# Reordering the softmax bookkeeping of paged decode attention between TensorE and VectorE

### What is the reference?

```python
def expand_kv(latent, w_ukv, k_nope_norm):
    kv = (latent @ w_ukv).reshape(latent.shape[:-1] + (MLA_HEADS, QK_NOPE + V_HEAD))
    return rms_norm(kv[..., :QK_NOPE], k_nope_norm), kv[..., QK_NOPE:]

def attend(q_nope, q_pe, k_nope, k_pe, v, mask):
    s = (jnp.einsum('...qhd,...khd->...hqk', q_nope, k_nope)
         + jnp.einsum('...qhr,...kr->...hqk', q_pe, k_pe)).astype(jnp.float32) * ATTN_SCALE
    p = jax.nn.softmax(jnp.where(mask, s, NEG_INF), axis=-1).astype(v.dtype)
    return jnp.einsum('...hqk,...khd->...qhd', p, v)

def mla_sample(...):
    ...
    def one(args):
        pages, qn, qp, lat_new, kp_new = args
        lat = jnp.concatenate([cache_lat[layer, pages].reshape(past, KV_LORA), lat_new], axis=0)
        kp = jnp.concatenate([cache_kpe[layer, pages].reshape(past, QK_ROPE), kp_new], axis=0)
        k_nope, v = expand_kv(lat, w_ukv, k_nope_norm)
        return attend(qn, qp, k_nope, kp, v, mask)
```

### What does the change do?

The two halves of `finished_scores` change places: pages 8 to 15 come first, at page 4, and pages 0 to 7 at page 5. TensorE's wait at page 8 asks for the first of them only, and its wait ahead of the sums now asks for both. The sums, the normalisation, the transpose and the copy of the sequence b-3 each move one page later in the loop. Behind the last sequence, VectorE does the scores and the maximum of the last sequence ahead of the normalisation, and TensorE the transpose and the spread of the maximum earlier among the gates.

```diff
@@ -931,7 +931,7 @@
             if p == 0 and not (isinstance(b, int) and b < 2):
                 pe.wait_ge(s_sub.sem, s_sub.at(l, b - 1))
             if p == NPG // 2 and not (isinstance(b, int) and b == 0):
-                pe.wait_ge(s_rot.sem, s_rot.at(l, b * 2))
+                pe.wait_ge(s_rot.sem, s_rot.at(l, b * 2 - 1))
             if not first_pages(b, p):
                 pe.wait_ge(pk_s.sem, pk_s.at(l, b * NPG + (p - 1)))
             r0 = HT * (p % (NPG // 2))
@@ -999,10 +999,10 @@
                     page_values(l, b - 2, 0)
                 if values and p >= 3:
                     page_values(l, b - 2, p - 2)
-                if older and p == 6:
-                    pe.wait_ge(s_rot.sem, s_rot.at(l, b * 2 - 1))
+                if older and p == 7:
+                    pe.wait_ge(s_rot.sem, s_rot.at(l, b * 2))
                     seq_sums(l, b - 3, 5 - par)
-                if older and p == 9:
+                if older and p == 10:
                     seq_transpose(l, b - 3, 5 - par)
                 if older and p == 11:
                     pe.wait_ge(s_done.sem, s_done.at(l, b - 2))
@@ -1051,12 +1051,12 @@
             quarter(b - 1, 0)
             seq_transpose(l, b - 2, 4)
             gate(l, 0, 2)
+            seq_max(l, b, 1)
             quarter(b - 1, 1)
+            seq_spread(l, b, 1)
             gate(l, 0, 3)
-            seq_max(l, b, 1)
             quarter(b - 1, 2)
             gate(l, 0, 4)
-            seq_spread(l, b, 1)
             quarter(b - 1, 3)
             gate(l, 0, 5)
             seq_sums(l, b - 1, 4)
@@ -1948,14 +1948,14 @@
                 V.tensor_reduce(kss[:, par, p, :], ksqp[:, s, :].rearrange("p (h c) -> p h c", h=H), AX.X, ALU.add).then_inc(pk_ss.sem, 1)
                 if older and p == 1:
                     copy_values(l, b - 3)
+                if older and p == 8:
+                    normalise(l, b - 3, 5 - par)
+                if older and p == 10:
+                    keep(l, b - 3, 5 - par)
                 if tail and p in (4, 5):
-                    finished_scores(l, b - 1, 1 - par, p == 5)
-                if older and p == 7:
-                    normalise(l, b - 3, 5 - par)
+                    finished_scores(l, b - 1, 1 - par, p == 4)
                 if tail and p == 7:
                     halves_max(l, b - 1, 1 - par)
-                if older and p == 9:
-                    keep(l, b - 3, 5 - par)
                 if tail and p == 9:
                     page_max(l, b - 1, 1 - par)
                 if tail and p == 11:
@@ -1999,14 +1999,14 @@
             b = NB - 1
             copy_values(l, b - 2)
             split(l, U_D + 2)
-            normalise(l, b - 2, 4)
+            finished_scores(l, b, 1, True)
             finished_scores(l, b, 1, False)
-            finished_scores(l, b, 1, True)
             split(l, U_D + 3)
-            keep(l, b - 2, 4)
             halves_max(l, b, 1)
             page_max(l, b, 1)
+            normalise(l, b - 2, 4)
             split(l, U_D + 4)
+            keep(l, b - 2, 4)
             row_max(l, b, 1)
             split(l, U_D + 5)
             shift(l, b, 1)
```

### What did one profiled run look like?

The page is one execution under the profiler, slowest core; times in us unless marked ns, Lnnn a source line. Parts: engine busy times, 40 slices in busy tenths (PEclk is TensorE's granted clock), DMA queues, the critical chain, the costliest instruction groups (busy, mean ns, idle before and its releaser), DMA issues.

```text
span 1784.8 us, 34846 instructions
## 1 busy us (share of the span) xinstructions
PE 1634.4 (92%) x10972; PEld 1558.4 (87%) x10972; DVE 1035.5 (58%) x1557; ACT 956.1 (54%) x1664; POOL 439.3 (25%) x515
## 2 busy tenths in 40 slices
PE   7956899999999989999989478999999999899998
PEld 6845799999999989999978367999999999899998
DVE  5553577877735555554374635677776446555533
ACT  5674577767643444443355845766776444443431
POOL 1022136666650000000000221466666300000000
PEclk9977899999999999999999779999999999999999
DMA  6321144454354434444443112454443545344443
GB/s 220 118 69 51 45 131 149 149 155 150 100 178 131 154 116 146 152 150 145 141 148 121 52 48 63 138 153 150 149 152 116 159 135 157 111 144 150 152 149 104
DMA packets 113797, 232.06 MB, mean 130 GB/s; under 512 B 12801, under 2 KB 78402, under 8 KB 113410
## 3 DMA queue, kind: packets, MB, share of 16 engines
q1 hardware_dynamic: 111458, 222.94, 40.1%
q0 software_dynamic: 2208, 7.51, 1.2%
HBM read 227.93 MB, written 2.46 MB: 129 GB/s over the span
## 4 chain that ended last, share of the span: by engine, by line
PE 70%; DVE 8%; ACT 8%; issue 6%; DVEq 4%; ACTq 2%; POOLq 1%; DMA 1%; POOL 0%; SPq 0%
PE PS L705 44%; PE PS L943 16%; ACT L1170 2%; DVE sraw L1889 1%; PE PS L730 1%; ACT ksqp L1170 1%; DVEq L1890 1%; PE PS L938 1%; PE PS L976 1%; ACTq L1174 1%; PE PS L977 1%; ACT lt_hi L1170 1%; DVEq L1693 1%; DVE mx L1912 1%; DVEq L1601 1%
## 5 line engine op out<-in xcount | busy, mean ns | idle before, releaser
L1607 DVE TENSOR_TENSOR w_lo<-raw,w_hi 128x1024 fp32r<-128x1024 f32 x258 | 317.0, 1229 | 285.9 <-ACT w_hi L1170 272.9
L705 PE MATMUL PS<-h_hi,w_hi 128*128 128x320 f32 x1360 | 430.8, 317 | 31.5 <-DVE h_lo L1610 20.8
L705 PE MATMUL PS<-h_lo,w_hi 128*128 128x320 f32 x1360 | 425.4, 313 | 0.0
L705 PE MATMUL PS<-h_hi,w_lo 128*128 128x320 f32 x1360 | 425.1, 313 | 0.0
L1170 ACT ACTIVATE w_hi<-raw 128x1024 fp32r<-128x1024 f32 x258 | 272.0, 1055 | 161.8 <-PE PS L705 140.4
L705 PEld LDWEIGHTS PS<-h_hi,w_hi 128*128 128x128 f32 x1360 | 259.7, 191 | 40.7 <-issue 24.1
L705 PEld LDWEIGHTS PS<-h_lo,w_hi 128*128 128x128 f32 x1360 | 260.1, 191 | 0.5
L705 PEld LDWEIGHTS PS<-h_hi,w_lo 128*128 128x128 f32 x1360 | 259.9, 191 | 0.0
L943 PE MATMUL PS<-comb_hi,lt_hi 128*128 128x288 f32 x1024 | 240.7, 316 | 0.0
L1170 ACT ACTIVATE ksqp<-PS 128x512 f32<-128x512 f32 x256 | 152.4, 595 | 156.7 <-PE PS L943 155.1
L1948 DVE TENSOR_REDUCE kss<-ksqp 128x8 f32<-128x512 f32 x256 | 172.4, 680 | 105.3 <-ACT ksqp L1170 102.8
(11 more groups left out here) (294 smaller groups left out, 2696.4 us busy)
## 6 DMA issues: line engine op xcount, KB each, us to landing
raw<-in_stream SPq DMA_DIRECT2D x258, 512.0 KB, 3.6
tpage<-in_tcache SPq DMA_DIRECT2D x256, 192.0 KB, 2.4
rrow<-in_rcache SPq DMA_DIRECT2D x256, 128.0 KB, 2.6
x<-in_xT SPq DMA_DIRECT2D x2, 640.0 KB, 5.4
sbias<-in_sbias POOLq DMA_DIRECT2D x2, 640.0 KB, 6.2
out_yT<-x SPq DMA_DIRECT2D x1, 1280.0 KB, 4.5
const<-in_consts SPq DMA_DIRECT2D x1, 1088.0 KB
wgate<-in_wgate POOLq DMA_DIRECT2D x2, 512.0 KB, 3.7
```

The source lines that it names most:

```text
L705: done = mm(out, w[:, slot, c], a, start=first and n == 0 and m == 0, stop=last and n == len(pairs) - 1 and m == 2)
L1607: V.tensor_tensor(w_lo[:, s, :], raw[:, s, :], f(w_hi[:, s, :]), ALU.subtract).then_inc(lo_done.sem, 1)
```

### How long did it take before?

| | |
|---|---|
| time, median of 3 runs | 1786.13 us (1785.8 to 1786.48) |
| time of the profiled execution | 1786.48 us |
| its span in the profile | 1784.8 us |
| PE (TensorE) busy | 1634.4 us, 92% |
| DVE (VectorE) busy | 1035.5 us, 58% |
| ACT (ScalarE) busy | 956.1 us, 54% |
| POOL (GpSimd) busy | 439.3 us, 25% |
| chain that ended last | PE 70%, DVE 8%, ACT 8%, issue 6%, DVEq 4% |

### What happened to the run time?

The kernel now needs 0.86% more time.

| | before | changed |
|---|---|---|
| time, median of 4 runs each | 1786.31 us | 1801.04 us (1800.81 to 1805.01) |
| ratio to before | | 1.0086 (95% interval 1.0068 to 1.0103) |
| time of the profiled execution | 1786.48 us | 1804.05 us |
| its span | 1784.8 us | 1802.5 us |
| PE busy | 1634.4 us | 1641.7 us |

What follows compares the result with a forecast made beforehand. The prediction took TensorE to set the pace, with short waits for VectorE. Two layers of 3.2 us behind the pages plus 1 us in the page loop made 7.4 us, hence 1793.5 us, range 1788.5 to 1798.0 us.

Steps and rivals of the forecast that it cites:

- TensorE waits about 4.7 us in each layer for the normalisation: Behind the pages: normalisation ends at about 488.9, TensorE reaches the transpose needing it at 484.21; about 4.7 us a layer.
- the earlier maximum and spread give back the wait of 1.32 us at the next sums, and perhaps 0.4 us of smaller waits: Behind the pages: moving these steps earlier can return part, the 1.32 us wait and perhaps 0.4 us more.
- 3.0 to 3.5 us a layer: Behind the pages: loss left from the 4.7 us normalisation wait after what the earlier maximum and spread give back.
- the page loop costs about 1 us in all: Page loop: new copy wait less the absorbed spread wait, net 0 to 0.3 us in five sequences of two layers.
- a new wait of about 0.6 us: Page loop: copy behind page 10's reduction ends at about 431.0, TensorE asks just ahead of the maximum's transpose at 430.48.
- the swapped halves bring nothing, as page 8 waits for the low part of the next page block: Page loop: rotary banks release earlier, but page 8's 0.49 us wait ends with the low-part subtraction; no gain.

### Why was the prediction wrong on the size, and right on the direction and the places?

**Main cause of the result.** Behind the last sequence, VectorE does the normalisation of an older sequence behind the score halves, a weight split and the page maximum. TensorE's program asks for it before it may go on with the gates, and stands still for 5.9 us in each layer. With the normalisation and its copy put back on VectorE, and all else left as changed, the kernel took 1791.9 us, where the whole change took 1801.04 us, and 1803.07 us in a second measurement. The stage behind the pages tells what it is worth: 169.2 us in each layer before and 175.5 us after, 6.3 us more; with the normalisation put back 169.7 us in the layer where the clock stayed up, and 171.2 us in the other. The smaller part of the loss, 2.3 to 2.5 us in each layer, arises in the page loop.

**Step "TensorE waits about 4.7 us in each layer for the normalisation": right in place, too short by 1.2 us.** The forecast took VectorE's work in its new order with the durations that each piece had before. In the changed trace the first product of the score halves took 1.69 us instead of 0.88, the second 0.99 instead of 0.69 and the maximum of the halves 1.49 instead of 1.25, together 1.35 us more; the normalisation's own product took 0.78 instead of 1.04. The two places in the trace before, the normalisation and the first product:

```profile
481.17 1.04 DVE L1930 TENSOR_SCALAR olat<-olat,linv 128x256 f32<-128x256 f32 x1
482.13 0.88 DVE L1889 TENSOR_TENSOR sraw<-sraw,kss 128x512 f32<-128x512 f32 x1
```

While the first product ran in the changed kernel, GpSimd ran a subtraction of the page rows over two thirds of it:

```profile
482.52 1.61 POOL L659 TENSOR_TENSOR r_lo<-rrow,r_hi 128x512 fp32r<-128x512 f32 x1 [3.50 <-ACT r_hi L1170]
```

In the kernel before, the normalisation stood in that place. In the whole trace of the changed kernel, 13 of the 32 products of this kind took 1.56 us or more, and each of them had this subtraction beside it for over 1.0 us; the other 19 took at most 1.00 us and had it for 0.52 us at most. That GpSimd is what slows VectorE is a reading of these overlaps; it was not tested by itself.

**Step "the earlier maximum and spread give back the wait of 1.32 us at the next sums, and perhaps 0.4 us of smaller waits": right on the sums, nothing beyond.** The waits at these sums, 1.3 us in the first layer and 1.0 us in the second, went. No other wait behind the pages became shorter. With the normalisation put back they went as well, but TensorE waited 1.16 us for the maximum and 0.34 us for its spread in their place.

**The first step that failed: the sum "3.0 to 3.5 us a layer" behind the pages held no term for TensorE's clock.** The idle stretch brought the granted clock down from 1.00 to 0.50. Behind it the transposes' four matmuls took 0.85 us and the gate 4.86 us, each from its first matmul to the next group's, where they had taken 0.36 and 3.60 us. With 36 unused matmuls put in the place of the idle time, and VectorE's normalisation as late as in the changed kernel, the clock stayed at 1.00, the gate took 3.60 us, and the stage took 173.9 us instead of 175.5: 1.6 us a layer are the clock's. A second pair of traces gave 2.0 and 2.8 us. The page "TensorE: Matmul & The Clock Gate" of the Trainium skill, section "What's actually happening", says that the throttled state is the default and that activity releases the throttle; the trace agrees, with 0.50 behind 5.9 us of idle and 1.00 with filler in it. So one layer behind the pages is 5.9 us of wait, plus 1.6 us of low clock, less about 1.2 us that came back at the sums: 6.3 us, as measured.

**The second step that failed: "the page loop costs about 1 us in all". It named the right wait and gave it the wrong size.** With the page loop's part alone the kernel took 1790.79 us beside 1785.36 us, and the loop took 2.5 us more in each layer, in four of the five sequences that were counted. The forecast said that TensorE gets a new wait of about 0.6 us, ahead of the transpose of the maximum, for the output copy of an older sequence, and that the wait of 0.55 us at the spread of the maximum absorbs it. The changed trace shows the copy where it was forecast, and an idle time of 0.53 us ahead of the transpose. But this wait cost more than its idle time: in the trace before, the next page's first matmul started 0.02 us after the transpose (at 430.48), in the stream; after the wait it started 0.40 us after it.

```profile
430.50 0.28 PE L938 MATMUL PS<-q,lt_hi 128*128 x1
```

The page behind it starts 1.1 us later in the sequence, 0.6 us are taken back at the spread, and 0.45 to 0.76 us stay in each of four sequences, 2.3 us a layer. Why the next page follows only after 0.40 us is not shown, and it is not the price of every wait: behind the spread the next page started 0.33 us later with the wait of 0.55 us, and 0.36 us later without it.

**Step "the swapped halves bring nothing, as page 8 waits for the low part of the next page block": right.** With the swap alone the kernel took 1784.8 us beside 1785.36 us, ratio 0.9999 (0.9984 to 1.0013). The semaphore that was released earlier was not the last one that page 8 waited for: it still started 0.29 us after the low part ended. In that kernel the sums also stand in front of page 8 and ask for both halves, so no run shows what the earlier release is worth with the sums elsewhere.

**The sum.** Two layers of 2.3 us in the loop and 6.3 us behind it are 17.2 us in the traced executions; the medians differed by 14.7 us in one measurement and 18.1 us in the other. Beside the forecast of 7.4 us that is 9.8 us more: 3.6 us from the page loop, 3.2 us from the clock, 2.4 us from the longer wait for the normalisation, and 0.6 us because less came back.

### What carries over to other kernels?

When an instruction is moved behind others on one engine, follow it to the engine that asks for it, and compare the moment of asking with the moment at which the new order delivers: here a delivery that had been 2.0 us early became 5.9 us late. A wait can cost more than its length: here the work behind the long one ran at the lower clock, for 1.6 us more a layer, and behind the short one in the page loop the following matmul started 0.40 us after the released one instead of 0.02 us. Releasing a semaphore earlier pays only where it is the last one to come.

### What did the runs show of the hardware?

- An idle stretch of 5.9 us of TensorE was followed by a granted clock of 0.50 in every traced execution of the changed kernel and in both layers, and a 1.16 us wait was followed by one in one layer of two. The low clock cost 1.6 us a layer where 3.6 us of work behind the wait ran at it, 2.0 us where 4.3 us did and 2.8 us where 6.2 us did; what of it fell into the idle time (mean clock 0.73 over the wait) cost nothing.
- The same product of VectorE, 128x512 from on-chip memory, took 0.67 to 1.70 us within the trace before. In that of the changed kernel all that took 1.56 us or more ran beside a subtraction on GpSimd for over 1.0 us; that this is the cause was not tested.
